# The own-column tiles of an in-projection multiplied as plain f32, and a stage border that no longer waits for the last stores

## The diff under test

The 11 last tiles of the in-projection are no longer split. Once the last products that need x_lo's own columns are done, GpSimd adds x_hi and x_lo back to a whole f32 x in the place of x_lo (the last full tile multiplies its own-column part first, for that). The tiles' raw weights go to seven buffers, the three raw ones and the places of the four hi and lo ones, and eight f32 products a tile take the place of 24 f32r ones. At the end of the stage SyncE loads only tile 0's features and tokens and four of six gate weights ahead of the border; tile 1's, and the other two weights, are issued behind it. The stores of o_shift and o_h are issued earlier, and the stage no longer waits for the gate's store and for k_swapped (their semaphores last over the border, and their users wait). GpSimd takes over the `branch` stores from SyncE.

```diff
 class Units:
-        self.lo, self.hi = ([st.sb(f"{tag}_{n}{s}", [P, KD, P], F32R) for s in range(2)] for n in ("lo", "hi"))
+        for name, ring in (("lo", self.lo), ("hi", self.hi)):
+            for s in range(2):
+                whole[name, s] = over(st.nc, f"{tag}_whole_{name}{s}", [P, KD, P])
+                ring.append(st.sb(f"{tag}_{name}{s}", [P, KD, P], F32R))
...
-        self.hi_at = {min(self.last[j - 2] + 2, self.first[j] - 2): j for j in range(2, len(tiles))}
+        self.hi_at = {min(self.last[j - 2] + 2, self.first[j] - 2): j for j in range(2, plain)}
+        self.whole = [self.raw[(plain + i) % 3] for i in range(3)] + [whole[name, j % 2] for j in (plain - 2, plain - 1) for name in ("hi", "lo")]
+        self.freed_by = {plain + i: plain - 2 + (i - 3) // 2 if i < len(self.whole) else plain + i - len(self.whole) for i in range(3, len(tiles) - plain)}
...
     def load(self, eng, j):
+        if j >= self.plain:
+            slot = (j - self.plain) % len(self.whole)
+            if j in self.freed_by:
+                eng.wait_ge(self.ready, self.closed_by[self.freed_by[j]])
+            else:
+                eng.wait_ge(self.rest, j - 2)
+            eng.dma_start(self.whole[slot][:], self.tiles[j][0]).then_inc(self.whole_arrived[slot], 16)
+            return
...
     def half(self, pe, slot, operands, banks, x_ready=None):
+        if j >= self.plain:
+            i = j - self.plain
+            w = self.whole[i % len(self.whole)]
...
+            for k in range(second * KD // 2, (second + 1) * KD // 2):
+                mm = pe.matmul(self.bank(u, banks), w[:, k, :], xw[:, k, col:col + n], start=(k == 0), stop=(k == KD - 1), skip_group_check=True)
...
 stage_projection_and_features, SyncE:
+                whole_at = lambda slot: [j for j, by in sorted(dense.freed_by.items()) if dense.last[by] + 1 == slot]
                 for slot in SLOTS:
...
+                    for j in whole_at(slot):
+                        dense.load(sp, j)
...
                     if slot == ROOM_FREE_AT:
+                        for s in range(2):
+                            sp.wait_ge(S(f"last{s}"), NRW)
+                        sp.dma_start(io["o_shift"], last[:]).then_inc(S("stored"), 16)
+                        sp.wait_ge(S("h_last"), 3 * KM)
+                        sp.dma_start(io["o_h"], hl[:]).then_inc(S("stored"), 16)
...
                     if slot == FIRST_TILES_AT:
...
-                        for t in range(2):
-                            load_features(sp, env, io, t, st.sem)
-                            load_tokens(sp, env, io, t, st.sem)
-                for s in range(2):
-                    sp.wait_ge(S(f"last{s}"), NRW)
-                sp.dma_start(io["o_shift"], last[:]).then_inc(S("stored"), 16)
-                sp.wait_ge(S("h_last"), 3 * KM)
-                sp.dma_start(io["o_h"], hl[:]).then_inc(S("stored"), 16)
+                        load_features(sp, env, io, 0, st.sem)
+                        load_tokens(sp, env, io, 0, st.sem)
+                        first_aside(2, 4)
+                    if slot == QKV_AT[KM] + 1:
+                        sp.wait_ge(dense.used, dense.closed_by[qkv[KM]])
+                        for b in range(2):
+                            sp.dma_start(env["room"].k_swapped[64 * b:64 * b + 64], env["room"].k[64 - 64 * b:128 - 64 * b]).then_inc(S("k_swapped"), 16)
                 sp.wait_ge(S("stored"), 32)
                 sp.wait_ge(S("conv_stored"), 32 * KM)
-                sp.wait_ge(S("gate_stored"), 16)
                 for s in range(2):
                     sp.wait_ge(S(f"recurrence_stored{s}"), 16 * KM // 2)
-                sp.wait_ge(S("k_swapped"), 32)
...
 GpSimd:
+                def whole_x(first, end):
+                    hi, lo = (x[:, :, first:end].bitcast(F32) for x in (xh, xl))
+                    pool.wait_ge(dense.ready, dense.half_at[WHOLE_X_AT - 1][0] + 1)
+                    pool.tensor_tensor(env["xw"][:, :, first:end], hi, lo, ALU.add).then_inc(S("x_whole"), 1)
...
 stage_delta, SyncE ahead of its loop:
+                aside.prompt.load_sinks(eng)
+                for j in range(4, WEIGHTS_EARLY):
+                    load_first_aside(eng, env["weights"], io, j, st.sem)
+                load_features(eng, env, io, 1, S)
+                load_tokens(eng, env, io, 1, S)
                 eng.dma_start(S0c[:], io["s0"]).then_inc(S("state0_in"), 16)
-                aside.prompt.load_sinks(eng)
+                eng.wait_ge(S("gate_stored"), 16)
                 aside.load_mem(eng)
```

More of the change, by code:

```diff
@@ L138, in sem, with over, __init__ @@
         return self.sems[name]
+def over(nc, name, shape):
+    with nc.sbuf_tensor(name, shape, F32) as view:
+        return view
 class Units:
-    def __init__(self, st, tag, tiles):
-        self.tiles = tiles
+    def __init__(self, st, tag, tiles, plain):
+        self.tiles, self.plain = tiles, plain
         self.raw = [st.sb(f"{tag}_raw{s}", [P, KD, P]) for s in range(3)]
-        self.lo, self.hi = ([st.sb(f"{tag}_{n}{s}", [P, KD, P], F32R) for s in range(2)] for n in ("lo", "hi"))
+        self.lo, self.hi, whole = [], [], {}
+        for name, ring in (("lo", self.lo), ("hi", self.hi)):
+            for s in range(2):
+                whole[name, s] = over(st.nc, f"{tag}_whole_{name}{s}", [P, KD, P])
+                ring.append(st.sb(f"{tag}_{name}{s}", [P, KD, P], F32R))
         self.arrived = [st.sem(f"{tag}_w_arrived{s}") for s in range(3)]
@@ L156, in __init__ @@
         self.half_at = {s: (u, i) for u, unit in enumerate(units) for i, s in enumerate(unit[0:2])}
-        self.first = [parts[0][2][0] for _, _, parts in tiles]
-        self.last = [parts[-1][2][1] for _, _, parts in tiles]
+        self.first = [min(slots[0] for _, _, slots in parts) for _, _, parts in tiles]
+        self.last = [max(slots[1] for _, _, slots in parts) for _, _, parts in tiles]
         self.closed_by = [max(u for u, unit in enumerate(self.units) if unit[0] == j) + 1 for j in range(len(tiles))]
-        self.hi_at = {min(self.last[j - 2] + 2, self.first[j] - 2): j for j in range(2, len(tiles))}
+        self.hi_at = {min(self.last[j - 2] + 2, self.first[j] - 2): j for j in range(2, plain)}
         self.lo_at = {s + 1: j for s, j in self.hi_at.items()}
-        self.load_at = {s: j + 3 for s, j in self.lo_at.items() if j + 3 < len(tiles)}
+        self.load_at = {s: j + 3 for s, j in self.lo_at.items()}
+        self.whole = [self.raw[(plain + i) % 3] for i in range(3)] + [whole[name, j % 2] for j in (plain - 2, plain - 1) for name in ("hi", "lo")]
+        self.whole_arrived = [st.sem(f"{tag}_whole_arrived{s}") for s in range(len(self.whole))]
+        self.freed_by = {plain + i: plain - 2 + (i - 3) // 2 if i < len(self.whole) else plain + i - len(self.whole) for i in range(3, len(tiles) - plain)}
     def closed_at(self, slot):
@@ L192, in half @@
         j, col, n = self.units[u]
-        xh, xl = operands[self.tiles[j][1]]
+        xh, xl, xw = operands[self.tiles[j][1]]
+        if j >= self.plain:
+            i = j - self.plain
+            w = self.whole[i % len(self.whole)]
+            if not second:
+                pe.wait_ge(self.whole_arrived[i % len(self.whole)], 16 * (i // len(self.whole) + 1))
+                pe.wait_ge(self.used, u - len(banks) + 1)
+            for k in range(second * KD // 2, (second + 1) * KD // 2):
+                mm = pe.matmul(self.bank(u, banks), w[:, k, :], xw[:, k, col:col + n], start=(k == 0), stop=(k == KD - 1), skip_group_check=True)
+            if second:
+                mm.then_inc(self.ready, 1)
+            return
         if x_ready:
@@ L240, in score @@
             pe.wait_ge(S("key_mask_in"), 16)
+            pe.wait_ge(S("k_swapped"), 32)
         for g in range(2):
@@ L433, in stage_projection_and_features @@
         hown = room[:, PAD + 6 * T:PAD + 6 * T + KM * NOWN].rearrange("p (f t) -> p f t", f=KM)
-        gate_all = xc[:, 0:KM * NOWN].rearrange("p (f t) -> p f t", f=KM)
+        gate_all = m[:, 0:KM * NOWN].rearrange("p (f t) -> p f t", f=KM)
         g2 = sqk[:, 0:MIX]
@@ L486, in stage_projection_and_features @@
         GATE_AT = RW_AT[NRW - 1] + 3
+        WHOLE_X_AT = dense.first[dense.plain - 1] + 2
         SLOTS = range(END + 6)
@@ L545, in store_turned, with first_aside @@
                         sp.dma_start(io["tokens"][n, TT - 1, 0:NS, f * P:(f + 1) * P], turned[kind][0:NS, count * P:(count + 1) * P]).then_inc(S(f"{kind}_stored"), 16)
+                def first_aside(first, end):
+                    for j in range(first, end):
+                        load_first_aside(sp, [w[:, 0:D].rearrange("p (k f) -> p k f", k=KD) for w in env["weights"]], io, j, st.sem)
                 sp.dma_start(vec[:], io["vec"]).then_inc(S("vec_in"), 16)
@@ L569, in _ @@
                         store_turned(x, "v", 0)
[L570 to L573, removed]
                     for f in at(LX_AT, slot + 5):
@@ L585, in _ @@
```

(53 more changed lines are left out.)

## The computation

```python
def run(x, lru_buf, lru_h, shift, S, ffn_buf, attend, mk, mv):
    xn = rmsnorm(x, norm_mix[l])
    lru_x, lru_y, swa_p, rw, gl = jnp.split(xn @ w_in[l], IN_SPLITS, axis=-1)
    xc, lru_buf = causal_dwconv(lru_x, lru_buf, lru_conv_w[l])
    hA, lru_h = rg_lru(xc + lru_conv_b[l], lru_h, ...)
    oA = hA * jax.nn.gelu(lru_y)
    q, k, v = jnp.split(swa_p, [...], axis=-1)
    oB, kb, vb = attend(q, k, v, swa_sink[l])            # windowed attention
    oC, shift, S = rwkv_mix(rw, shift, S, ...)           # delta-rule recurrence
    gates = jax.nn.sigmoid(gl + b_gate[l])
    merged = sum(gates[:, :, n] * (o @ w_branch[l, n]) for n, o in enumerate((oA, oB, oC)))
    x = x + merged @ w_out[l]
    ...                                                  # cross attention and a convolved FFN
```

## Baseline

| | before |
|---|---|
| median of 3 runs | 990.9 us (990.33 to 993.97) |
| the profiled execution's own time | 990.83 us |
| its span in the trace, slowest core (3) | 989.3 us |
| cores | 973.4 to 989.3 us |
| TensorE busy | 861.5 us (87%), 9077 products |
| VectorE / ScalarE / GpSimd busy | 483.1 / 332.5 / 127.8 us |
| the 28 tiles' lo parts on VectorE (L182) | 33.9 us, 1209 ns each |
| moved by DMA | 133.72 MB, mean 135 GB/s |

### Profiler output for the unedited kernel

The page is one execution under the profiler, slowest core; times in us unless marked ns, Lnnn a source line. Parts: engine busy times, 40 slices in busy tenths (PEclk is TensorE's granted clock), DMA queues, the critical chain, the costliest instruction groups (busy, mean ns, idle before and its releaser), DMA issues. The chain is left out here.

```text
span 989.3 us, 24626 instructions; the slowest of 8 cores (973.4 to 989.3 us)
## 1 busy us (share of the span) xinstructions
PE 861.5 (87%) x9077; PEld 781.3 (79%) x9077; DVE 483.1 (49%) x1115; ACT 332.5 (34%) x671; POOL 127.8 (13%) x312
## 2 busy tenths in 40 slices
PE   5998989898988288879889999997959989999996
PEld 4896778677768277868788888876849969999996
DVE  3568686868855034444554543443234121577601
ACT  6564756657683013122111211111141221322201
POOL 0001110111101013020230230220000000122200
PEclk9999999999976679779889999898559987999999
DMA  8224232423446764321443243204039952788750
GB/s 257 81 64 94 70 115 66 128 73 104 112 141 171 202 199 129 93 62 45 110 130 90 85 137 97 80 24 153 12 108 320 324 221 91 237 269 268 241 175 28
DMA packets 78932, 133.72 MB, mean 135 GB/s; under 512 B 17184, under 2 KB 50848, under 8 KB 78304
## 3 DMA queue, kind: packets, MB, share of 16 engines
q1 hardware_dynamic: 71504, 104.93, 35.3%
q0 software_dynamic: 6880, 25.07, 8.2%
q10 hardware_dynamic: 432, 2.14, 0.6%
HBM read 113.98 MB, written 18.11 MB: 134 GB/s over the span
## 5 line engine op out<-in xcount | busy, mean ns | idle before, releaser
L209 PE MATMUL mix_dense<-x_hi,win_win_hi 128*128 128x384 f32 (+2 forms) x432 | 141.6, 341 | 18.5 <-DVE x_lo L863 11.7
L209 PE MATMUL mix_dense<-x_lo,win_win_hi 128*128 128x384 f32 (+2 forms) x432 | 134.8, 325 | 0.0
L1339 PE MATMUL delta_aside<-room,weights 128*128 128x146 f32 (+1 forms) x640 | 128.9, 349 | 2.1 <-ACT room L1249 2.1
L1339 PEld LDWEIGHTS delta_aside<-room,weights 128*128 128x128 f32 x640 | 102.2, 202 | 12.4 <-issue 2.2
L209 PEld LDWEIGHTS mix_dense<-x_hi,win_win_hi 128*128 128x128 f32 x432 | 88.7, 205 | 28.0 <-issue 27.1
L1579 ACT COPY delta_off_times_inverse<-delta_inverse 128x256 f32<-128x256 f32 (+1 forms) x86 | 31.0, 360 | 202.3 <-PE delta_inverse L1812 200.5
L209 PEld LDWEIGHTS mix_dense<-x_lo,win_win_hi 128*128 128x128 f32 x432 | 88.7, 205 | 0.3
L209 PE MATMUL mix_dense<-x_hi,win_win_lo 128*128 128x384 f32 (+2 forms) x432 | 83.2, 321 | 4.9 <-DVE win_win_lo L182 4.9
L209 PEld LDWEIGHTS mix_dense<-x_hi,win_win_lo 128*128 128x128 f32 x432 | 70.5, 201 | 6.3 <-issue 6.0
L2347 PE MATMUL late_dense<-room,weights 128*128 128x146 f32 x560 | 70.7, 287 | 0.0
L2347 PEld LDWEIGHTS late_dense<-room,weights 128*128 128x128 f32 x560 | 70.1, 189 | 0.0
(11 more groups left out here) (344 smaller groups left out, 1514.2 us busy)
## 6 DMA issues: line engine op xcount, KB each, us to landing
win_win_raw<-in_w_in SPq DMA_DIRECT2D x28, 512.0 KB, 4.1
weights<-in_w_in POOLq DMA_DIRECT2D x18, 512.0 KB, 4.3
weights<-in_w_up SPq DMA_DIRECT2D x18, 512.0 KB, 5.0
weights<-in_w_mem_kv POOLq DMA_DIRECT2D x16, 512.0 KB, 4.3
AR<-in_w_up SPq DMA_DIRECT2D x10, 512.0 KB, 4.8
B_K<-scratch_features SPq DMA_DIRECT2D x16, 256.0 KB, 6.5
K_B_tok<-scratch_tokens SPq DMA_DIRECT2D x8, 512.0 KB, 6.0
weights<-in_w_down SPq DMA_DIRECT2D x8, 512.0 KB, 4.8
```

Source lines behind the costliest of these rows:

```text
L209: mm = pe.matmul(self.bank(u, banks), w[j % 2][:, k, :], x[:, k, col:col + n], start=(i == 0), stop=(i == len(products) - 1), skip_group_c ...
L1339: mm = pe.matmul(self.out(u), left, right, start=(k == 0), stop=(k == KD - 1), skip_group_check=True)
```

## Expected

TensorE was taken to set the time, much of it idle or at a low clock. Border -13, clock behind it -2, waits -9.6, in-projection clock -3, products +6.5 gave -21 us: 970 us, range 958 to 982.

## Measured

Run time went down by 1.5%.

The changed kernel takes 977.3 us (median of 4 runs, 972.99 to 978.70) against 991.3 us before (median of 4 as well): ratio 0.9848, 95% interval 0.9811 to 0.9884, or 14 to 15 us less. Ratios here leave out executions that the chip had slowed, while the medians beside them count all.

A forecast was written before the change was run, and what follows sets the result against it.

The forecast's parts named there:

- The border's size: Stage border after the in-projection: some 13 of the 16.5 us that TensorE stands idle there go.
- the queue: SyncE at the border: its remaining loads (tile 0's, two weights, k_swapped) end about 3 us after the last product.
- the wait for the last store: Border before the change: SyncE issues its last store at 337.14 us and waits until 346.7, holding the other engines.
- The in-projection's waits: TensorE's waits for split weights vanish, 9.6 us: 6.7 us behind ScalarE's rounding and 2.9 us behind VectorE.
- The products' surcharge: In-projection's unsplit tiles: f32 products cost 6.5 us more, 2.0 for two 272-column tiles, 4.5 for nine of 208.
- The price of 1.93 ns a column: f32 product cost, from eight of 146 columns in 2.26 us; puts eight of 272 columns at 4.2 us.
- The clock ahead of the border: In-projection: with the waits gone TensorE's clock holds better, for perhaps 3 us.
- its forecast, 5.3 us against 6.1: In-projection as a whole: waits give 9.6 us and the clock 3 us, added product time costs 6.5 us.
- The clock behind the border: The aside's first products after the border: a shorter idle stretch leaves a better clock, 2 us back.

## Review

### Why the prediction was right in its direction and range, and where its sum was wrong

The forecast was 970 us with a range of 958 to 982; it came to 977.3, 14 to 15 us faster and not 21.

- **Main cause of the gain: the stage border, as forecast.** Before, SyncE issued tile 1's loads, two more gate weights and two stores ahead of the border, and every engine stood until the last store had landed. SyncE's wait for it on core 3 (6.5 us in the mean of the cores):

```profile
SPq L625 <- DMA out_o_h<-mix_h_last: 7.0, 1, 7.0
```

  TensorE idled 15.7 us in the mean of the cores, after the change 4.9 us. With only the border changed and the tiles still split the kernel took 980.5 us against 993.6 us beside it (ratio 0.9869); with the unsplit tiles and the loads, stores and waits put back ahead of the border, 987.5 us (0.9947). With both it is 0.9848.
- **The border's size: forecast 13 us, measured 10.9.** The forecast let the queue end 3 us behind the last product, and so it did (core 7: 330.49 against 327.42 us). It left out the 2.0 us between the end of SyncE's last issue and its first one in the next stage, which stay when no store is waited for (330.49 to 332.52). What now sets that queue stands ahead of it: on seven of the eight cores SyncE waits 7.0 to 8.5 us for the store of V_tok before it issues tile 0's loads, where it waited 4.0 to 5.7 us before the change. No run tried that wait.
- **The share of the late stores depends on what is queued in front of them.** The forecast named the wait for the last store. With these two stores put back at the end and the rest of the change kept, the idle stretch was 8.1 us, 3.2 us more, and the kernel took 980.6 us. With the loads of tile 1 and two weights put back in front of them too, it was 16.9 us. The loads cost twice, in SyncE's issue time and by delaying the store behind them (its wait was 7.7 us with them and 4.1 us without, in the mean of the cores). How much the stores alone, moved early with the loads left in place, would give was not run.
- **The in-projection's waits: forecast to vanish (9.6 us). This step failed.** From the first ly tile to the last product TensorE idled 12.9 us, 1.7 us less than before. It no longer waited for split weights (10.7 us in the mean before), but for VectorE's keys, 0.6 us before and 9.1 us after. VectorE had waited before as well, for the stores of ly 0 and 1 to free their two buffers; this is the kernel before, core 3:

```profile
DVE mix_ly L876 <- DMA scratch_branch<-mix_ly: 8.9, 2, 6.2
```

  In the mean it was 8.7 us before and 12.0 us after. A faster TensorE reached this chain and stood at it; the forecast looked only at TensorE's own waits. With four ly buffers the wait was gone, the last product ended at 318.8 us instead of 326.0, and the kernel took 967.1 us. With four buffers and split tiles it took 976.2 us. So the unsplit tiles are worth about 2 us (0.9869 to 0.9848) behind the ly wait, and about 10 us (0.9821 to 0.9724) without it; at the next stage's first product it is 3.7 and 7.9 us.
- **The products' surcharge: forecast 6.5 us, measured about 2.3.** The price of 1.93 ns a column came from products of 146 columns (eight take 2.26 us, 2.19 us from start to start); wider ones cost less a column. VectorE's steps behind two neighbouring tiles stood 2.81 us apart at 208 columns (317.45 and 320.26 us) and 3.66 us at 272 (323.93 and 327.59), 1.69 and 1.68 ns a column. Before, split tiles of 208 columns ran 2.69 us apart (their lo products started at 315.69 and 318.38 us on core 3), and a tile of 272 took about 3.03 us (3.2 less the overlapping tail of 0.16). That is 9 x 0.12 + 2 x 0.63 = 2.3 us.
- **The clock ahead of the border: forecast 3 us, estimated 6 to 9.** From the first ly product to the last one TensorE was busy for 49.7 us after and 55.9 before, though its products cost 2.3 us more at the same clock; against the kernel with the border alone changed (53.9 us) it is 4.2 us less. With the 2.3 us added, that leaves 8.6 and 6.5 us. The granted clock there was 0.87 against 0.76 and 0.78, and a low clock is dear. The same eight lo products of 208 columns before, on core 3, at a granted clock of 0.50 (1.2 GHz) and later of 1.00 (2.4 GHz):

```profile
296.84 2.00 PE L209 MATMUL mix_dense<-x_hi,win_win_lo 128*128 128x208 f32 x8 [0.53 <-DVE win_win_lo L182]
318.38 1.05 PE L209 MATMUL mix_dense<-x_hi,win_win_lo 128*128 128x208 f32 x8
```

  That it is all the clock is inferred from this and not from a run.
- **Lost ahead of the own-column tiles: 2.7 us, not in the forecast.** The first ly product starts at 263.4 us, 260.7 before. GpSimd's add of x_hi and x_lo held VectorE up; with the add on VectorE it starts at 261.1.
- **That the in-projection came out near its forecast, 5.3 us against 6.1, is luck.** The waits gave 8 us too little and the stretch ahead took 2.7; the products cost 4 us less than forecast and the clock gave 4 to 6 us more.
- **The clock behind the border: forecast to give 2 us, measured nothing.** From the first product to the first full tile it took 38.8 us before and 38.8 us after, and the granted clock of the first 8 us was 0.58 and 0.60. An idle stretch of 5 us left it at a low clock like one of 16 us.
- **1.3 us were lost again later**, in the 637 us after the border. No run singles out a place; the cores of one execution differ by more there (629 to 642 us before).

Why the ly stores freed their buffers later after the change is argued and not shown. It is not the move of the stores to GpSimd: with that move and split tiles the wait was 8.7 us, as before. It may be the seven prefetched loads, which take the DMA share of 272 to 290 us from 0.46 (core 3) to 0.89 (core 7), while the slowest of these stores landed after 10.1 us in place of 7.5; a run with fewer weight buffers was not made.

### What to carry to other kernels

At a stage border, what counts is not only which store is waited for but everything queued in front of it: move loads that the next stage needs late behind the border, and issue the stores as soon as their data is there. Before an engine is freed of waits, look at the waits of the engine that feeds it in the same stretch: a buffer that is freed only by a store (here two ly buffers of 208 columns) caps the gain. Here two more buffers, in a place no longer in use, were worth about 5 us with split tiles, the removed work about 2 us with two buffers, and both together about 14 us. Two changes that share such a cap must be tried together; alone, either looks small.

### What the runs showed of the hardware

- An add of 1664 f32 columns on GpSimd (with one of 512 behind it, 5.12 us in all) held VectorE up: its step of 192 columns took 3.53 us in place of 0.42, and the one of 16 columns 1.25 us in place of 0.23. The same add of 1664 columns took 3.77 us on GpSimd and 1.88 us on VectorE. The Trainium skill, page "SBUF — State Buffer", section "SBUF: two separate sides", says that the two engines share a port pair by "an exclusive lock, not a bandwidth split", which a VectorE operation with two SBUF inputs needs too; the trace agrees, as the step of 192 columns, begun at 250.81 us, ended at 254.34, 0.2 us after the add (254.12).
- Eight f32 products of 272 columns from unsplit weights cost 3.66 us against about 3.03 us for 24 f32r ones, and at 208 columns 2.81 against 2.69 us. Per column of one product that is 1.68 to 1.69 ns against about 0.46 to 0.54: a plain product takes 3 to 4 times as long, and there are a third as many.
- After idling 4.9 us TensorE came back as slow as after 15.7 us: the granted clock of the next 8 us was 0.60 and 0.58 in the mean of the cores.
